# Gate weights over blocks 17 to 80, w_out cast once in DRAM, the order of the front and the tail tiles changed

### Which function is being tuned?

```python
D_MODEL, BATCH, SEQ, W_A, W_B = 4096, 4, 4096, 2048, 2048
mod = silu(c) @ w_ada + b_ada                 # (B, 3 D): shift, scale, gate
shift, scale, gate = split(mod, 3)
h = rmsnorm(x, norm_g) * (1 + scale) + shift
proj = h @ w_in                               # 4096 -> 14336 columns
a_b, a_c, a_x, a_z, b_v, b_g, b_z = split(proj)
y_a = a_b * causal_conv3(a_c * a_x) * silu(a_z)
u   = causal_conv31(b_v * sigmoid(b_g)) + conv_b_b
y_b = silu(layernorm(u)) * silu(b_z)
x   = x + gate * (concat(y_a, y_b) @ w_out)   # gate is first needed here
return rmsnorm(x, final_g)
```

### Which lines change?

- The gate's 64 halves of w_ada are multiplied one a block, in blocks 17 to 80, behind slot 2. Each half now gets a column of PSUM of its own, and VectorE adds the two halves and the bias at block 81. There is still one buffer. GpSimd issues the load of block b+1's half at the end of its turn for block b, behind quarter 0 of block b+2, which waits for slot 7 of block b.
- During blocks 18 to 105 GpSimd copies w_out to DRAM as bf16, 64 quarters from DRAM to DRAM with a cast; blocks 112 to 143 load this copy, without a cast.
- At the front c has a semaphore of its own and is loaded first, then the halo and x, then the constants; GpSimd issues five halves of w_ada and goes on with the others once six of the eight groups of x are there.
- The 28 tail tiles are laid into the regions of the operand buffer in the order in which the last block's slots free them, four tiles a region, in pieces of 1 KB; each group of four is loaded after its slot rather than after the last one.

```diff
--- before.py
+++ after.py
@@ -13,6 +13,8 @@
 CONV_A = 3
 CONV_B = 31
 HALO = 32
+CAST_FROM, CAST_TO = 18, 106
+GATE_SPAN = 64
 H = 512
 T = 2 * H
 HH = HALO // 2
@@ -175,7 +177,7 @@
     win = din("w_in", [NWIN, 4, 128, QW]).ap()
     wout = din("w_out", [NOUT, 4, 128, QW]).ap()
     consts = {}
-    NCONST = 12
+    NCONST = 11
     NA = 2 * KC
     for name, width in (("b_scale", KC), ("b_shift", KC), ("b_gate", KC), ("ng", KC), ("wA", CA * CONV_A),
                         ("wB", CA * CONV_B), ("bB", CA), ("lng", CA), ("lnb", CA), ("fg", KC), ("hm", 1)):
@@ -185,6 +187,7 @@
     co_d = nc.dram_tensor("co_d", [2 * CA, 128, T], F32).ap()
     v_d = nc.dram_tensor("v_d", [2 * CA, 128, T], F32).ap()
     u_d = nc.dram_tensor("u_d", [CA, 128, 2, HH + 2 * H], F32).ap()
+    wb_d = nc.dram_tensor("wb_d", [NOUT, 4, 128, QW], BF16).ap()
     pl_d = nc.dram_tensor("pl_d", [3, 4, 128, KP * H], BF16).ap()
     zr_d = nc.dram_tensor("zr_d", [KC // 2, 128, 2, T], F32).ap()
     zt_d = nc.dram_tensor("zt_d", [KC // 2, 128, 2, T], F32).ap()
@@ -320,7 +323,7 @@
 
         def wdram(b):
             kind, p, i, w = blocks[b]
-            return wout[i] if kind == "out" else win[w]
+            return wb_d[i] if kind == "out" else win[w]
 
         def ps_scale(j):
             return (psY[0], psY[1], psZ, psX)[j // 2 if j < 8 else j % 4]
@@ -330,6 +333,7 @@
             return shw[:, 2 * w + n:2 * w + n + 1]
 
 
+        d_c = sem("d_c")
         d_const, d_xh = sem("d_const"), sem("d_xh")
         d_x = [sem("d_x%d" % g) for g in range(8)]
         d_w = [[sem("d_w%d%d" % (s, i)) for i in range(4)] for s in range(2)]
@@ -346,6 +350,7 @@
         d_ll = [sem("d_ll%d" % k) for k in range(4)]
         d_lst = [sem("d_lst%d" % k) for k in range(4)]
         d_yst = [sem("d_yst%d" % k) for k in range(2)]
+        d_wb = sem("d_wb")
         d_tr = [sem("d_tr%d" % k) for k in range(4)]
         d_xr = sem("d_xr")
         d_zb = [sem("d_zb%d" % k) for k in range(5)]
@@ -428,10 +433,11 @@
         def shift_upto(b):
             return KC + min(KC, KC * (b + 1) // CA)
 
-        gate_from = NWIN + 2
-        gate_upto = lambda b: 2 * KC + max(0, min(KC, (b + 1 - gate_from)))
-        gate_done = gate_from + KC - 1
-        assert gate_done < 2 * NWIN
+        gate_from = CA + 1
+        gate_at = {gate_from + i * GATE_SPAN // NA: 2 * NA + i for i in range(NA)}
+        assert len(gate_at) == NA
+        gate_done = max(gate_at)
+        assert gate_done < 2 * NWIN - 2
 
         def ada_buf(m):
 
@@ -441,10 +447,7 @@
 
         def ada_units(b):
             lo = shift_upto(b - 1) if b > 0 else KC
-            hi = shift_upto(b)
-            if b >= gate_from:
-                lo, hi = gate_upto(b - 1), gate_upto(b)
-            return range(2 * lo, 2 * hi)
+            return range(2 * lo, 2 * shift_upto(b))
 
         def program_pe(e):
             def ones(rhs, out, width=H):
@@ -455,16 +458,19 @@
                 buf, d_half, count = ada_buf(m)
                 e.wait_ge(d_half, count)
                 out = psS[:, 128 + u:129 + u]
+                start, stop = f == 0, f == 1
                 if m < NA:
                     out = ps_scale(u // 2)[:, u:u + 1]
                     if m % 4 == 0 and m >= 32:
                         e.wait_ge(v_g, 2 * (m // 4 - 7) if m < 48 else m // 4 - 3)
                 elif m >= 2 * NA:
+                    out = psS[:, 128 + m - NA:129 + m - NA]
+                    start, stop = True, True
                     e.wait_ge(a_sm, issued[0])
                 for k in range(KP):
                     ins = e.matmul(out, lhsT=buf[:, k * 128:(k + 1) * 128],
-                                   rhs=cact_b[:, f * KP + k:f * KP + k + 1], start=(f == 0 and k == 0),
-                                   stop=(f == 1 and k == KP - 1))
+                                   rhs=cact_b[:, f * KP + k:f * KP + k + 1], start=(start and k == 0),
+                                   stop=(stop and k == KP - 1))
                 ins.then_inc(p_ada, 1)
 
             def smallp(b):
@@ -549,6 +555,8 @@
                     ones(sq[:], psO)
                 for m in halves[:len(halves) // 2]:
                     ada(m)
+                if b in gate_at:
+                    ada(gate_at[b])
 
                 e.wait_ge(a_y0, b + 1)
                 e.wait_ge(v_t2, b + 1)
@@ -707,7 +715,7 @@
                 e.dma_start(out=region(loc[q][name]), in_=pl_d[q - 1, plain].rearrange(
                     "p (k t) -> p k t", t=H)).then_inc(d_tr[k], 16)
 
-            e.wait_ge(d_const, 16 * NCONST)
+            e.wait_ge(d_c, 16)
             e.activation(out=cpp[:], in_=cpp[:], func=AF.Silu).then_inc(a_c, 1)
             e.wait_ge(d_xh, 16)
             e.activation(out=sqh, in_=xh, func=AF.Square).then_inc(a_hsq, 1)
@@ -1215,11 +1223,6 @@
                 return e.tensor_tensor(out=out, in0=ps, in1=out, op=ALU.add)
 
             e.memset(ones_f[:], 1.0).then_inc(v_one, 1)
-            e.wait_ge(d_const, 16 * NCONST)
-            e.tensor_scalar(out=cn["wB"][:], in0=cn["wB"][:], scalar1=0.5, scalar2=None,
-                            op0=ALU.mult).then_inc(v_wb, 1)
-            e.tensor_scalar(out=bb2[:], in0=cn["bB"][:], scalar1=2.0, scalar2=None,
-                            op0=ALU.mult).then_inc(v_wb, 1)
             e.wait_ge(a_c, 1)
             e.tensor_copy(out=cact_b[:], in_=cpp[:]).then_inc(v_cab, 1)
             e.wait_ge(a_hsq, 1)
@@ -1248,6 +1251,11 @@
                 e.wait_ge(a_rs, hf + 1)
                 step(e.reciprocal(out=psV[hf][:], in_=psV[hf][:]))
             after()
+            e.wait_ge(d_const, 16 * NCONST)
+            e.tensor_scalar(out=cn["wB"][:], in0=cn["wB"][:], scalar1=0.5, scalar2=None,
+                            op0=ALU.mult).then_inc(v_wb, 1)
+            e.tensor_scalar(out=bb2[:], in0=cn["bB"][:], scalar1=2.0, scalar2=None,
+                            op0=ALU.mult).then_inc(v_wb, 1)
             for j in range(KP):
                 e.wait_ge(p_ada, 4 * j + 4)
                 g2 = gsc[:, 2 * j:2 * j + 2]
@@ -1306,8 +1314,15 @@
                 if b == gate_done + 1:
                     e.wait_ge(p_ada, 3 * NA)
                     e.wait_ge(p_small, len([b2 for b2 in small if b2 <= b]))
-                    e.tensor_tensor(out=gate[:], in0=psS[:, 128 + 2 * KC:128 + 3 * KC], in1=cn["b_gate"][:],
-                                    op=ALU.add).then_inc(v_gate, 1)
+                    for f in range(2):
+                        if f == 1:
+                            after()
+                        ins = e.tensor_tensor(out=gate[:], in0=psS[:, 128 + NA + f:128 + 2 * NA:2],
+                                              in1=(gate, cn["b_gate"])[f == 0][:], op=ALU.add)
+                        if f == 0:
+                            step(ins)
+                        else:
+                            ins.then_inc(v_gate, 1)
                 if b == HF + 2:
                     e.wait_ge(a_ln, 1)
                     e.reciprocal(out=hs, in_=hs).then_inc(v_hf, 1)
@@ -1391,7 +1406,7 @@
                 t, dst = tail_tile(n)
                 if n >= 4:
                     e.wait_ge(d_tl[(n - 4) // 4], 16 * 4)
-                scaled(dst, dst, cn["fg"][:, t:t + 1], by_half(rz)).then_inc(v_end, 1)
+                scaled(dst, dst, cn["fg"][:, t:t + 1], by_tail(rz, n)).then_inc(v_end, 1)
 
         def tail_tile(n):
 
@@ -1399,7 +1414,12 @@
                 s = (NB - 2 + n // 2) % 2
                 return KC - 4 + n, (tile1, tile2)[n % 2](s)
             k = n - 4
-            return k, by_half(ops[:, k * 2 * T:(k + 1) * 2 * T].bitcast(F32))
+            L = loc[3]
+            r0 = [L[name] for name in ("A11", "S1", "S2", "S4", "S3", "A12", "A22")][k // 4]
+            return k, bass.AP(ops, 4 * (k % 4) * W7 + r0 * H, [[KP * W7, 128], [W7, 4], [1, H]]).bitcast(F32)
+
+        def by_tail(ap, n):
+            return by_half(ap) if n < 4 else ap.rearrange("p (f t) -> p f t", t=H // 2)
 
         def program_pool(e):
             def quarter(b, i):
@@ -1410,6 +1430,8 @@
                     e.wait_ge(v_t2, b - 1)
                     if b - 2 in small:
                         e.wait_ge(p_small, small[b - 2] + 1)
+                if blocks[b][0] == "out":
+                    e.wait_ge(d_wb, 16 * 4 * NOUT)
                 e.dma_start(out=wq[s][i][:], in_=wdram(b)[i]).then_inc(d_w[s][i], 16)
 
             nh = [0]
@@ -1423,6 +1445,8 @@
                     e.dma_start(out=buf, in_=wada[k // 2][:, (k % 2) * QW:(k % 2 + 1) * QW]).then_inc(d_half, 16)
                 nh[0] = max(nh[0], m)
 
+            ada_upto(5)
+            e.wait_ge(d_x[5], 16 * (KC // 8))
             ada_upto(NA - 4)
             for i in (3, 1, 2, 0):
                 quarter(0, i)
@@ -1430,10 +1454,17 @@
             for i in (3, 1, 2, 0):
                 quarter(1, i)
             ada_upto(NA + 5)
+            def cast_upto(n):
+
+                for k in range(nc_done[0], n):
```

(25 more changed lines are left out.)

### Where does the old version spend its time?

How to read it: one execution, slowest core, us unless ns; L and a number is a source line. 1 busy time by engine, 2 the same in 40 slices (tenths; PEclk the granted TensorE clock), 3 DMA queues, 4 the chain that set the end, 5 groups by cost and what they waited for, 6 DMA issues and landing times.

```text
span 4305.3 us, 66708 instructions; the slowest of 8 cores (4274.5 to 4305.3 us)
## 1 busy us (share of the span) xinstructions
PE 3744.5 (87%) x22818; PEld 1767.4 (41%) x22818; DVE 3033.4 (70%) x4106; ACT 826.4 (19%) x1237; POOL 405.9 (9%) x772
## 2 busy tenths in 40 slices
PE   0119999999999999999999999999999989888881
PEld 0014444444444444444444444444444434333330
DVE  1462222389999999888888788898998666555455
ACT  1201110122221111111221222222221222211110
POOL 1011111000000000011111111100000000000000
PEclk9959999999999999999999999999999999999995
DMA  9799999877767878769899999877777999999998
GB/s 188 159 168 174 183 182 185 157 157 158 153 129 148 175 171 172 165 130 169 161 175 170 169 178 173 161 151 152 146 133 175 196 223 226 234 209 235 234 233 292
DMA packets 298396, 769.40 MB, mean 179 GB/s; under 512 B 34768, under 2 KB 84048, under 8 KB 298064
## 3 DMA queue, kind: packets, MB, share of 16 engines
q0 software_dynamic: 110592, 402.70, 58.2%
q1 hardware_dynamic: 162704, 337.27, 25.9%
q10 hardware_dynamic: 24768, 25.17, 1.9%
HBM read 1011.72 MB, written 155.98 MB: 271 GB/s over the span
## 4 chain that ended last, share of the span: by engine, by line
PE 55%; DMA 27%; DVE 7%; issue 4%; SPq 4%; POOL 0%; ACT 0%; DVEq 0%; ACTq 0%; POOLq 0%
PE psY L494 29%; PE psZ L494 14%; DMA aq<-w_ada 9%; PE psX L494 9%; DMA yu<-w_ada 5%; DMA ub<-xT 4%; SPq L1617 3%; DMA zt_d<-ob 3%; DMA outT<-yu 2%; PE psS L484 2%; DMA ops<-pl_d 1%; DMA ob<-xT 1%; DVE ops L857 1%; PE psS L465 1%; DMA zr_d<-ob 1%
## 5 line engine op out<-in xcount | busy, mean ns | idle before, releaser
L494 PE MATMUL psY<-ops,wq 128*128 128x512 bf16 x6912 | 1542.2, 379 | 22.9 <-ACT ytmp L792 9.8
L494 PEld LDWEIGHTS psY<-ops,wq 128*128 128x128 bf16 x6912 | 675.5, 98 | 846.3 <-issue 38.3
L892 DVE SCALAR_TENSOR_TENSOR acc<-ub,c_wB,acc 128x512 f32<-128x512 f32 (+1 forms) x928 | 630.7, 746 | 0.0
L494 PE MATMUL psY<-ops,tt 128*128 128x512 bf16 x2304 | 549.1, 394 | 74.1 <-ACT ob L742 74.0
L494 PE MATMUL psZ<-ops,tt 128*128 128x512 bf16 x2304 | 527.0, 382 | 20.2 <-DVE ops L1374 20.2
L494 PE MATMUL psX<-ops,wq 128*128 128x512 bf16 x2304 | 537.6, 388 | 0.0
L494 PE MATMUL psZ<-ops,wq 128*128 128x512 bf16 x2304 | 521.2, 379 | 1.3 <-DVE ops L1287 1.3
L1413 POOL DMA_DIRECT2D wq<-w_in x448 | 236.7, 529 | 2384.4 <-PE psZ L494 1145.3
L494 PEld LDWEIGHTS psY<-ops,tt 128*128 128x128 bf16 x2304 | 227.5, 101 | 360.3 <-issue 120.1
L494 PEld LDWEIGHTS psZ<-ops,tt 128*128 128x128 bf16 x2304 | 226.7, 99 | 298.5 <-issue 31.8
L494 PEld LDWEIGHTS psZ<-ops,wq 128*128 128x128 bf16 x2304 | 225.1, 98 | 274.9 <-issue 4.7
(11 more groups left out here) (174 smaller groups left out, 2640.3 us busy)
## 6 DMA issues: line engine op xcount, KB each, us to landing
wq<-w_in POOLq DMA_DIRECT2D x448, 512.0 KB, 7.9
wq<-w_out POOLq DMA_DIRECT2D x128, 512.0 KB, 11.4
yu<-w_ada POOLq DMA_DIRECT2D x102, 512.0 KB, 18.6
aq<-w_ada POOLq DMA_DIRECT2D x90, 512.0 KB, 9.9
yu<-xT SPq DMA_DIRECT2D x64, 512.0 KB, 9.2
raw_d<-ob SPq DMA_DIRECT2D x25, 1024.0 KB, 20.3
ops<-pl_d ACTq DMA_DIRECT2D x12, 2048.0 KB, 17.7
yu<-raw_d SPq DMA_DIRECT2D x84, 256.0 KB, 5.9
```

The source lines that it names most:

```text
L494: ins = e.matmul(out[:, 0:H], lhsT=weights[j], rhs=op(j, r), start=(start and j == 0), stop=(stop and j == KP - 1), skip_group_check=True)
L892: ins = e.scalar_tensor_tensor(out=out, in0=src, scalar=tap(k), in1=out, op0=ALU.mult, op1=ALU.add)
```

### How long did it take before?

| | |
|---|---|
| median of the runs | 4312.23 us |
| profiled execution, its own time | 4306.89 us |
| its span (slowest core, core 1) | 4305.3 us |
| TensorE busy | 3744.5 us (87%) |
| VectorE busy | 3033.4 us (70%) |
| weights' queue (q0), 402.70 MB | 58.2% of the 16 DMA engines' time |
| 0 to 100 us: TensorE busy, DMA share | 9.08 us, 0.98 |
| 100 to 200 us | 12.39 us, 0.87 |
| 200 to 300 us | 14.89 us, 0.89 |
| 300 to 400 us | 78.20 us, 1.00 |
| 400 to 700 us | 277.08 us, 1.03 |
| 1200 to 1900 us | 686.73 us, 0.73 |

### What was predicted before the run?

TensorE was taken to bound every block. 4312 + 228 (waits) - 75 (out projection) - 25 (front) - 15 (tail) - 10 (waits elsewhere) = 4415, said as 4400 us for shorter early latency; range 4310 to 4460.

### Did it help?

Change in run time: +8.1%.

The changed kernel took 4662.07 us (median) against 4312.23 us: a ratio of 1.0811, 95% interval 1.0794 to 1.0828. The forecast was 4400 us, in a range of 4310 to 4460 us. The profiled execution's slowest core was core 2, with a span of 4656.2 us. Medians are over all executions and ratios over the undisturbed ones, since in some executions the cores of one half of the chip show a lower clock and take some per cent longer.

What follows compares the result with a forecast made beforehand.

Steps and rivals of the forecast that it cites:

- the price of the wait: Gate blocks: 3.5 to 5 us of wait in each of 64 blocks, 270 us, net of the old waits +228 us.
- That a wait put into a block lengthens the kernel: All blocks: TensorE is the bound, busy for 686.73 of 700 us from 1200 to 1900 us, so waits add time.
- That the load is now issued one slot later for an unchanged place of use: Gate's halves: issued behind slot 7, wanted behind slot 2 as before, leaving some 6 us for a 10.6 us load.
- The size of the wait, 4.2 us a block: Gate's 64 blocks: 3.5 to 5 us of wait expected in each, taken as 4.2 us, which is 270 us.
- That the latency may shorten in the early blocks: Early blocks, DMA share 0.73: gate loads may land somewhat sooner, so 4400 us was said rather than the summed 4415.
- The gain in the out projection, 75 us: Out projection: TensorE idles 39 and 47 us at DMA shares 0.94 and 0.96; half the weight traffic leaves, 75 us back.
- Front and tail, 25 and 15 us: Front: x early in gaps of the DMA engines, 25 us; tail: loads start up to six slots earlier, 15 us.

### Why the kernel became slower, and why the forecast was too small

The main cause of the 350 us is the place of the gate's loads of w_ada. In the changed kernel each half is issued behind the last slot of a block and its matmuls stand behind slot 2 of the next. That left 5.5 us on average, while the load took 11.5 us (median) to land. TensorE waited for every one of the 64 halves, 6.35 us each, 406.4 us in all, against 43.6 us in the old kernel, and the product behind each wait ran slowly, for another 116 us more than in the old kernel. With the same loads and the same traffic but the matmuls behind slot 5, the kernel took 4252.15 us instead of 4662.07 (ratios to the old kernel 0.9915 and 1.0811), and 21.0 us of those waits were left; with the load issued 3.5 us earlier instead it took 4327.22 us (1.0095).

The step that failed is the price of the wait, 228 us net in the forecast: it came to 363 us of waits and 116 us of slow products. The forecast, step by step:

- That a wait put into a block lengthens the kernel, since TensorE is the bound: right. Blocks 17 to 81 took 493.9 us more, and all 64 waits stand in them.
- That the load is now issued one slot later for an unchanged place of use, which leaves some 6 us for it: right, 5.66 us in the block looked at and 5.5 us on average.
- The size of the wait, 4.2 us a block: too small, as 6.35 us were waited, 138 us more over 64 blocks. The forecast took 6 us from a single load of 10.6 us and then went from 4.6 down to 4.2 us. From issue to use the loads took 11.9 us on average. In the old kernel 33 of the 64 loads were issued alone and landed after 8.2 us (median), and 31 directly behind a weight quarter, after 10.1 us; in the changed kernel 63 stand directly behind a quarter, and the median of all is 11.5 us. The copy right behind them is a small part of that: without a copy beside them the median was 11.1 us and the waits 377.6 us. What lengthened them from 10.1 to 11.1 us stays open.
- That the latency may shorten in the early blocks, where the DMA share was 0.73: wrong. It averaged 12.2 us over the first 32 loads and 11.1 us over the other 32, and each half was waited for 6.8 us up to 2400 us and 5.1 us behind that.
- The step that was missing, and so stood at nothing: what TensorE's clock does behind the wait. The granted clock fell to 0.50 during the wait, and slot 3 began at that level. From the start of its first to that of its last matmul it took 5.26 us on average after a wait, and 3.24 us in kernels and blocks without one, 129 us over the 64 blocks. The Trainium skill, in "TensorE: Matmul & The Clock Gate", Part 1, says that "the default state is throttled, and activity releases the throttle"; the trace agrees, with 0.50 from 1529 to 1537 us and 1.00 from 1539 us on, after matmuls had run again for some 4 us. A wait of this length is thus to be priced at more than itself: here 6.35 us of wait cost 2.0 us more. In blocks 17 to 81 the gate's waits rose from 32.3 to 406.4 us and the excess of slow slots from 13 to 129 us, which makes 490 us of the 494.
- The gain in the out projection, 75 us: the right cause, and somewhat low, as those blocks gained 109 us. The copy alone is worth 83 us of it on the slowest core and 89 us as a median of the cores: with the gate's matmuls behind slot 5, the out projection took 892.6 us without the copy and 809.2 us with it. The stage's DMA share fell from 0.94 to 0.83 and TensorE's wait for ScalarE's read of slot 1, 74.0 us in the old kernel, vanished; the granted clock rose from 0.96 to 0.99.
- What the forecast left out of the same sum: the copy's price in the blocks ahead. In the changed kernel itself it does not show apart, as TensorE has no wait for ScalarE in blocks 17 to 81 there. With the long waits taken away it shows: with the gate's matmuls behind slot 5 the kernel took 4252.15 us with the copy and 4214.35 us without (ratios to the old kernel 0.9915 and 0.9816). With the copy the DMA share of blocks 17 to 81 was 0.92, without it 0.85; in blocks 17 to 111 TensorE waited 76.3 us for ScalarE's read of slot 5 with the copy and 2.0 us without. ScalarE in turn waited 185.5 us for loads of convolution results and 165.0 us for their stores with the copy, 98.9 us and 40.0 us without. Followed back from each of TensorE's waits, ScalarE's last wait was for such a store in 44 of the 76 us and for a load in 32; that earlier landings would free it is read from this chain and was not tried by itself.
- Front and tail, 25 and 15 us: small, of the right sign and each too high, as 15.7 us went up to the end of block 16 and 9.7 us in the tail. Neither change was tried by itself.

What the change would have given without the misplaced load is 25 to 37 us: it took 4262.69 us (ratio 0.9942) with the gate's old schedule and 4252.15 us (0.9915) with its matmuls behind slot 5. The copy of w_out, which removes casts and halves the reads of the out projection, is a net loss: on the slowest core 129 us in blocks 17 to 111 against 83 us gained behind them, and 113 against 89 us as medians of the eight cores.

In a block where TensorE waited 9.08 us for its half, until 1534.37 us, the DMA engines were busy at a share of 0.95 to 1.42 from 1527 to 1533 us and stood idle from 1539 to 1545 us: the average share of a stretch does not tell how long one load takes. The Trainium skill, in "DMA: Bandwidth & Descriptors", in the section "Two DMAs through the same engine are not ordered", says that within one queue of one engine descriptors start in order but are pipelined. The runs fit this: with the copy issued right behind the halves, after them in the queue, the gate's 64 loads landed only 0.4 us later in the median where the matmuls stood behind slot 2 (11.5 us against 11.1 us with no copy beside them), and 1.1 us later where they stood behind slot 5 (12.1 us against 11.0 us).

### What carries over to other kernels?

When a load on a shared queue moves, write down the time from its issue to its use in slots of the bounding engine, and take the latency from many loads in that same position in the queue (directly behind another): here they took 10.1 us in the old kernel and 11.5 us in the new one, where the median of all old loads was 9.0 us. Price a wait of several us of TensorE with the slow start behind it, 2.0 us here. Work moved from a stage with a DMA share of 0.94 into one that has a share of 0.73 is not free when other transfers have been moved there too: sum the shares of all that is moved before the gain is booked.

### What did the runs show that was not expected?

- Short waits brought the slow slot as well as long ones: in the changed kernel slot 3 took 4.9 us after a wait of 2.5 us, 4.9 us after one of 6.4 us and 5.1 us after one of 9.7 us. With the load issued one slot earlier 29 of the 64 slots were slow: one wait of 1.8 us was followed by a slot 3 of 4.9 us, but one of 1.6 us by one of 3.2 us, and two waits of 2.9 us by 3.2 us and 4.9 us.
- Moving one issue by 3.5 us in 64 blocks (224 us) took 332 us off the profiled span: 282 us of waits and 77 us of slow matmuls, less what other waits took back.
- With the DRAM-to-DRAM copy packed from 0.73 to 2.2 quarters a block, blocks 82 to 111 took 197 us more than in the changed kernel, although the DMA share there was 0.85: TensorE waited 163.0 us for ScalarE's read of slot 5.
